# Constant TensorE products around the last four slots of expert rows, and another order of the last two slots on VectorE

**Profiler page.** One profiled execution on the slowest core, in us unless ns is written; L12 is line 12 of the kernel. 1 busy time (PEld: TensorE's weight loads), 2 busy tenths in 40 slices (PEclk: granted clock), 3 DMA queues, 4 the chain that ended last, 5 costly groups with the idle time before them and its releaser, 6 DMA issues.

```text
span 716.6 us, 10944 instructions; the slowest of 8 cores (714.7 to 716.6 us)
## 1 busy us (share of the span) xinstructions
PE 619.3 (86%) x4489; PEld 498.1 (70%) x4489; DVE 484.7 (68%) x808; ACT 309.3 (43%) x438; POOL 89.0 (12%) x124
## 2 busy tenths in 40 slices
PE   5999999999999989999999999999999897143333
PEld 4867876877989659888888899998778584000001
DVE  3879999657662447778888863348799616954444
ACT  3932216687453266565555543336825412200001
POOL 1000000320000000200000000008200002254540
PEclk9999999999999999999999999999999999555555
DMA  8935389808659897455555554136788962999994
GB/s 222 331 115 175 123 246 284 268 11 291 235 172 299 242 332 251 168 183 176 182 193 202 188 177 177 59 96 198 218 297 292 295 237 85 304 332 334 334 335 160
DMA packets 23808, 157.99 MB, mean 220 GB/s; under 512 B 2768, under 2 KB 3024, under 8 KB 6480
## 3 DMA queue, kind: packets, MB, share of 16 engines
q1 hardware_dynamic: 17280, 113.01, 47.7%
q0 software_dynamic: 6336, 44.04, 18.8%
q10 hardware_dynamic: 144, 0.26, 0.2%
HBM read 157.17 MB, written 0.13 MB: 220 GB/s over the span
## 4 chain that ended last, share of the span: by engine, by line
PE 61%; DVE 20%; DMA 11%; ACT 3%; issue 3%; SPq 0%; POOL 0%; DVEq 0%; POOLq 0%; ACTq 0%
PE ps L477 61%; DMA big<-in_peer_uv,big 10%; DVE big L1465 3%; DVE big L1490 1%; DMA x<-in_x 1%; DVE big L1806 1%; DVE hh L1781 1%; DVE big L1370 0%; DVE big L1842 0%; DVE hh L1438 0%; DVE split_hh L1777 0%; DVE x L1767 0%; ACT L2160 0%; ACT big L2155 0%; DVE big L2062 0%
## 5 line engine op out<-in xcount | busy, mean ns | idle before, releaser
L477 PE MATMUL ps<-big 128*32 128x256 f32 (+11 forms) x892 | 109.6, 441 | 76.6 <-DVE big L2133 68.9
L477 PEld LDWEIGHTS ps<-big 128*32 128x32 f32 (+5 forms) x892 | 57.8, 148 | 127.6 <-DVE big L2133 77.9
L477 PE MATMUL ps<-split_ffn_h,split_ffn_w 128*128 128x256 f32 (+1 forms) x720 | 124.0, 334 | 0.0
L477 PEld LDWEIGHTS ps<-split_ffn_h,split_ffn_w 128*128 128x128 f32 x720 | 109.3, 190 | 14.6 <-issue 0.4
L1671 DVE TENSOR_TENSOR split_ffn_w<-ring,split_ffn_w 128x2048 fp32r<-128x2048 f32 x33 | 75.7, 2294 | 26.3 <-ACT split_ffn_w L2401 26.3
L2401 ACT ACTIVATE split_ffn_w<-ring 128x2048 fp32r<-128x2048 f32 x33 | 63.0, 1909 | 28.8 <-PE ps L477 28.8
L2125 DVE SCALAR_TENSOR_TENSOR big<-big 128x1024 f32<-128x1024 f32 x32 | 39.2, 1227 | 41.9 <-DMA big<-in_peer_uv,big 41.9
L477 PE MATMUL ps<-split_hid_high,split_ffn_w 128*128 128x256 f32 x352 | 63.5, 283 | 0.0
L2164 ACT ACTIVATE big<-ps 128x512 f32<-128x512 f32 (+3 forms) x51 | 26.6, 547 | 77.7 <-PE ps L477 43.7
L477 PE MATMUL ps<-hh,ring 128*128 128x256 f32 x256 | 56.5, 379 | 0.0
L2684 POOL DMA_INDIRECT big<-in_peer_uv,big x31 | 42.8, 1379 | 106.8 <-DVE big L2095 62.8
(11 more groups left out here) (396 smaller groups left out, 998.4 us busy)
## 6 DMA issues: line engine op xcount, KB each, us to landing
ring<-in_w_mod SPq DMA_DIRECT2D x24, 1024.0 KB, 8.8
ring<-in_ffn_in SPq DMA_DIRECT2D x22, 1024.0 KB, 4.9
ring<-in_ffn_out SPq DMA_DIRECT2D x11, 1024.0 KB, 4.8
ring<-in_w_in SPq DMA_DIRECT2D x7, 1024.0 KB, 14.1
big<-in_w_own POOLq DMA_DIRECT2D x6, 896.0 KB, 7.9
ring<-in_w_out SPq DMA_DIRECT2D x5, 1024.0 KB, 13.9
ring<-in_xa_wk SPq DMA_DIRECT2D x4, 1024.0 KB, 8.6
ring<-in_xa_wv SPq DMA_DIRECT2D x4, 1024.0 KB, 8.2
```

The costliest lines, as they stand in the source:

```text
L477: return nc.tensor.matmul(out, lhsT, rhs, start=start, stop=stop, skip_group_check=True)
```

**Starting point.**

| what | value |
|---|---|
| timed runs | median 738.75 us, 717.86 to 741.42 (3 runs) |
| profiled execution | 719.19 us |
| its span, slowest core | 716.6 us (all cores 714.7 to 716.6) |
| TensorE matmul busy | 619.3 us (86% of the span) |
| VectorE busy | 484.7 us (68%) |
| ScalarE busy | 309.3 us (43%) |
| HBM read | 157.17 MB, 220 GB/s over the span |
| chain that ended last | PE 61%, DVE 20%, DMA 11%, ACT 3%, issue 3% |

**Task.**

```
h = rms_norm(x, norm2_g) * (1 + sc2) + sh2
# for each token and head: the 16 best of 128 x 128 experts, by the sums of two scores
share = softmax(best scores)                  # over the 16
y = sum over experts e of share[e] * gelu(h . peer_u[e]) * peer_v[e]
x = x + g2 * y
return rms_norm(x, norm_f_g)
```

**Change tried.** In TensorE's program ten constant products are put ahead of each of the last four slots, and five behind the last one. In VectorE's program the weights of the last but one slot are made ahead of the last slot's activations.

```diff
             for s_ in range(SLOTS):
+                if s_ >= SLOTS - 4:
+                    keep_clock(10)
                 pe.wait_ge(flag("expert_weights_ready"), s_ + 1)
                 if s_ == SLOTS - 1:
                     pe.wait_ge(flag("last_values_in"), 16)
...
             last.then_inc(made, 1)
+            keep_clock(5)
             turned_and_squared("turned", "final_sum", 2)
...
-            for n in range(SLOTS):
+            for n in range(SLOTS - 1):
                 activation_of(n)
                 if n:
                     pick_of(n - 1)
+
+            pick_of(SLOTS - 2)
+            activation_of(SLOTS - 1)
             pick_of(SLOTS - 1)
```

**After the run.** Run time went up by 0.76%.

The change makes the kernel slower by 0.76%: the ratio to the kernel before is 1.0076, with a 95% interval of 1.0062 to 1.0089, which is 5.5 us of 718.7 (the mean of 717.86 and 719.51). The ratio leaves out the executions of either kernel in which the cores of a die ran at a lower clock than the others, and three of the five timed ones of the kernel before are taken for such by their times; that is why its median, 738.75 us, lies above the time after.

A forecast was written before the change was run, and what follows sets the result against it. TensorE, working in order, was taken to become the limit over the last four slots. From the profiled 719.19 us, plus 6.6 for the later last slot, less 0.3 behind it: 725.5 us, range 719.5 to 734.

The forecast's parts named there:

- The place of the limit: Last four slots: ten products, 2.5 to 5.0 us, don't fit gaps of 3.4, 1.4 and under 1 us; TensorE becomes the limit.
- The first lot: Ten products ahead of slot 28, with that slot, all at the lower clock: 6.1 us from slot 27's end at 701.99.
- The likeliest case: Last four slots: lower clock through slot 28, full clock after; last slot ends at 717.2 us, 6.6 later than before.
- The other three lots with their slots: Slots 29 to 31, each with ten products ahead of it, at the full clock: 3 x 3.04 us.
- The tail: Behind the last slot: the full clock shortens two small products by about 0.3 us.
- The new order on VectorE: Last two slots: moves the last activation back by less than 0.5 us while TensorE is still behind; priced at nothing.
- The other side: End of kernel: products mostly in idle time at full clock, faster slots and tail: near 718.5 us; no separate chance given.
- The base of the sum: Whole kernel before the change: 719.19 us, its profiled execution, to which the predicted terms were added.

**Why the prediction held in its mechanism, and what it missed.**

**The main cause.** The kernel loses 0.76% because TensorE works through its program in order, and 40 constant products stand in it ahead of the last four slots, which come close together: in the profile before TensorE took them up 3.4, 1.4 and under 1 us apart. In the profile after, a lot of ten (the products ahead of one slot) takes 2.43 us at the full clock and its slot 0.57 us, and the last slot starts 6.3 us after its weights are made. The slots are numbered 0 to 31; from the end of slot 27 to the end of slot 31 the slowest core takes 13.49 us instead of 8.62, with five products ahead of each of the four 9.88, with twenty 23.08. With the products ahead of slot 28 alone the ratio is 0.9988 (0.9970 to 1.0005), with twenty ahead of each 1.0212 (1.0140 to 1.0285), with five 1.0012 (0.9984 to 1.0040): the loss follows the number of products that find no wait to lie in.

**The place of the limit: right.** The prediction said that ten products (2.5 to 5.0 us) don't fit into the gaps between the last slots and that TensorE becomes the limit. The lots took 2.43 us at the full clock and up to 4.57 at the start, by core, and on none of the eight cores does a row of TensorE behind slot 27 have idle time left until the last slot is done.

**The first lot: too dear. This is the term of the sum that failed.** The likeliest case let the first ten products and slot 28 run at the lower clock throughout, 5.0 + 1.08, about 6.1 us. Measured, 4.50 us on the slowest core (702.23 to 706.73): the clock rose inside the lot, at 705.4, so that its last products and slot 28 (0.57 us) ran at the full clock. On the eight cores it was 4.24 to 5.46 us. Even the three cores whose first lot ran at 0.50 to its end took 4.57 us for it, not 5.0, and 5.32 to 5.46 with the slot. The other three lots with their slots were put at 3 x 3.04 us and took 3.00 each. So the last slot ended 4.9 us later for its slot 27 (13.49 less 8.62), not 6.6. The Trainium skill, on the page "TensorE: Matmul & The Clock Gate", Part 1, says that the throttled clock is the default and that activity releases it; the trace agrees: 0.50 while TensorE was busy 3.24 us in 10, 1.00 soon after it had no break.

**The tail: right.** 0.3 us was put on two small products behind the last slot. From the end of slot 31 to the end of the span it is 5.61 us (715.79 to 721.4) after 5.99 before (710.61 to 716.6): 0.38 us back, of which 0.23 ahead of the issue of the output (3.49 us, 715.79 to 719.28, after 3.72, 710.61 to 714.33); the other 0.15 lie behind it, where TensorE has no work. Together: 4.87 - 0.38, and 0.31 for a slot 27 that ended later in this execution (702.30 after 701.99), are the 4.8 us between the two spans.

**The new order on VectorE.** It was priced at nothing while TensorE is behind. With the products in, the last weights are indeed ready 6.3 us before TensorE takes them, so no part of it is on the path there. What it is worth by itself wasn't asked: without any constant products the new order makes the kernel faster by 0.22% (ratio 0.9978, 0.9964 to 0.9993), and the trace of its slowest core shows 0.4 us of that, 0.15 in the last slots and 0.2 by a clock that rose for the tail on that core. The remaining 1.2 of 1.6 us has no cause that was shown; the interval goes from 0.5 to 2.6 us.

**The other side.** The strongest way to no loss was that the products run mostly in idle time and the faster slots and tail give back the rest, near 718.5 us. That holds only with ten products ahead of slot 28 alone (ratio 0.9988).

**The base of the sum: taken without a reason.** The number, 725.5 us, was 719.19 + 6.6 - 0.3 and so forecast slower by 0.9%; measured were 724.17 us and 0.76%. The base, 719.19 us, was one profiled execution, while the median of the first three timed ones of the kernel before was 738.75 us. Held against that median, 725.5 us reads as faster by 1.8%, the opposite of the sum's own terms and of what was measured; the prediction didn't say against which of the two it is to be read. The measured ratio bears out the lower base, as it rests on executions of 717.86 and 719.51 us. That 725.5 lies so near 724.17 is in part luck: in the two profiled executions, which the sum describes, the time rose by 3.98 us (719.19 to 723.17), not by 6.3.

**What to carry to other kernels.**

Work that only keeps a clock up belongs where the engine certainly waits; here TensorE paid for it in full, 2.43 us a lot, as soon as the next real work was ready, and at the end of this stream the last pieces came closer together (1.4 and under 1 us) than those ahead of them (about 3 us). Price such filler against the gap ahead of each piece that it precedes, one by one, and not against the idle share of the stage. With one lot instead of four the slowest core had the full clock from 706 us to the end of its work as well (on another core it fell from 0.81 to 0.50 ahead of the last slot), and even that paid nothing that can be measured: ratio 0.9988 (0.9970 to 1.0005).

**What the hardware showed that was not expected.**

The granted clock has a third value here. With all the products and VectorE's old order, two cores of a die were granted 0.81 from 705 us to the end, in every microsecond looked at and not as a mean of two levels, while the others had 1.00 in the same 4 us (a row for each core, columns as in the windows above):

```profile
core 4: us, PE busy (x) PEld busy (x) DVE busy (x) ACT busy (x) POOL busy (x), PEclk, DMA share, GB/s
708.00:712.00 4.00, 4.00 (x34) 3.36 (x33) 0.30 (x1) 1.47 (x2) 0.00 (x0) 0.81 0.00 0
...
core 5: us, PE busy (x) PEld busy (x) DVE busy (x) ACT busy (x) POOL busy (x), PEclk, DMA share, GB/s
708.00:712.00 4.00, 4.00 (x33) 3.25 (x31) 0.24 (x1) 1.41 (x2) 0.00 (x0) 0.81 0.00 0
...
core 6: us, PE busy (x) PEld busy (x) DVE busy (x) ACT busy (x) POOL busy (x), PEclk, DMA share, GB/s
708.00:712.00 4.00, 4.00 (x40) 2.94 (x40) 0.06 (x1) 0.00 (x0) 0.00 (x0) 1.00 0.00 0
...
core 7: us, PE busy (x) PEld busy (x) DVE busy (x) ACT busy (x) POOL busy (x), PEclk, DMA share, GB/s
708.00:712.00 4.00, 4.00 (x39) 3.47 (x38) 0.00 (x0) 0.26 (x2) 0.00 (x0) 1.00 0.00 0
```

On core 4, the slowest, a lot of ten took 2.88 us (705.88 to 708.76) there, against 2.43 at 1.00. In an execution with ten products ahead of slot 28 alone, cores 0 and 1 had 0.81. In the profiled execution of the change itself all eight cores had 1.00 in that window, so the loss is there without 0.81. Whether 0.81 lengthens other executions of it isn't shown; in the longest of the five, 725.74 us, the slowest core had a mean clock of 0.921 over its span and the others 0.925 to 0.931. The Trainium skill, on the page "TensorE: Matmul & The Clock Gate", tells of a peak-current limit at 13/16 of the clock that takes the whole die; 13/16 is 0.81, as the rows have it, but they show two cores of a die (4 to 7) at it and two at 1.00, and here the measurement decides.
